# First norm of a hybrid transformer block: spread weight row read from PSUM, products without a use during waits, X requested ahead of the weights

## What was changed

The spread row stays in two PSUM banks (`G[2]`, `G[3]`), where `norm_scale` reads it; the copies by ScalarE and their semaphore are gone. The mean plus EPS moves from ScalarE to VectorE (`norm_mean`). VectorE's order becomes scale 0, 1, 2, low 0, scale 3, low 1, 2, 3. The transposes of a tile wait for each half by itself. TensorE runs products whose result nobody reads: in the first layer 7 ahead of the spread and 3 behind it (128 columns), in the second 16 ahead of it and 14 behind it (512 columns, `keep_warm`), where the spread now also waits for `summed_up`. The transpose of the parameter rows moves from ahead of the first unit to its third tile, and ScalarE's copy of it behind all high parts. In the first layer all four tiles of X are requested ahead of the first weight unit, with the identity matrix behind the second tile.

```diff
+WARM_FIRST, WARM_SECOND = 7, 3
@@ the requests at the start
             sp.dma_start(X[:, 0, :], x[0, 0:P, :]).then_inc(x_in[0], 16)
             gain_rows(0)
-            sp.dma_start(ident[:, :], identity).then_inc(pre_i, 16)
             for t in range(1, TT):
-                if t == TT - 1:
-                    first_units(0, [0])
                 sp.dma_start(X[:, t, :], x[0, t * P:(t + 1) * P, :]).then_inc(x_in[t], 16)
-            first_units(0, range(1, RAW_SLOTS))
+                if t == 1:
+                    sp.dma_start(ident[:, :], identity).then_inc(pre_i, 16)
+            first_units(0, range(RAW_SLOTS))
             parameters(0)
@@ TensorE
             def spread_gain(one):
                 pe.wait_ge(gain_in, 16)
                 for a in range(2):
-                    nc.tensor.matmul(G[a][:, :], one, mix_gain[0:1, a * 512:(a + 1) * 512], start=True,
+                    nc.tensor.matmul(G[2 + a][:, :], one, mix_gain[0:1, a * 512:(a + 1) * 512], start=True,
                                      stop=True).then_inc(gain_spread, 1)
 
+            def warm_ones(n):
+                for _ in range(n):
+                    nc.tensor.matmul(G[0][:, 0:P], o_rows[:, 1, 1, :], o_rows[:, 1, 1, :], start=True, stop=True)
+
             def norm_turn(t):
-                pe.wait_ge(xn_done, 2 * (t + 1))
                 if t >= 2:
                     pe.wait_ge(nlo_done, 2 * (t - 1))
                 for a in range(2):
+                    pe.wait_ge(xn_done, 2 * t + a + 1)
                     bank = banks[4 + 2 * (t % 2) + a]
...
-                spread_gain(ones[0:1, :].bitcast(F32) if l else o_rows[0:1, 1, 1, :])
-                if l == 0:
+                if l:
+                    keep_warm(16)
+                    pe.wait_ge(summed_up, l)
+                    spread_gain(ones[0:1, :].bitcast(F32))
+                    keep_warm(14)
+                else:
+                    warm_ones(WARM_FIRST)
+                    spread_gain(o_rows[0:1, 1, 1, :])
+                    warm_ones(WARM_SECOND)
                     pe.wait_ge(pre_i, 16)
                 norm_turn(0)
                 norm_turn(1)
-                pe.wait_ge(par, 16 * 6)
-                nc.tensor.transpose(G[TT - 1][:, 0:N_ROWS], prow[:, :],
-                                    ident[0:N_ROWS, 0:N_ROWS]).then_inc(par_turned, 1)
                 for c in range(len(P_CHUNKS)):
                     def between(u, t, c=c):
                         if c == 0 and u == 0:
                             if 1 <= t < TT - 1:
                                 norm_turn(t + 1)
+                            if t == TT - 2:
+                                pe.wait_ge(par, 16 * 6)
+                                pe.wait_ge(xn_done, 2 * TT)
+                                nc.tensor.transpose(G[TT - 1][:, 0:N_ROWS], prow[:, :],
+                                                    ident[0:N_ROWS, 0:N_ROWS]).then_inc(par_turned, 1)
                             if t == TT - 1:
                                 pe.wait_ge(pcol_ready, 1)
@@ ScalarE, norm_squares
                                      accum_out=row_ss[:, 0, t:t + 1]).then_inc(ss_act, 1)
-                act.wait_ge(ss_act, t + 1)
-                nc.scalar.activation(row_ms[:, 0, t:t + 1], row_ss[:, 0, t:t + 1], ACT.Copy, scale=1.0 / D_MODEL,
-                                     bias=EPS).then_inc(ms_done, 1)
@@ ScalarE, order
                 for t in range(3):
-                    if t == (0 if l else 1):
-                        for a in range(2):
-                            act.wait_ge(gain_spread, a + 1)
-                            nc.scalar.activation(mix_gain[:, a * 512:(a + 1) * 512], G[a][:, :],
-                                                 ACT.Copy).then_inc(gain_ready, 1)
                     norm_squares(t)
                 norm_hi(0)
                 norm_squares(3)
                 norm_hi(1)
+                for t in range(2, TT):
+                    norm_hi(t)
                 act.wait_ge(par_turned, 1)
                 nc.scalar.activation(pcol[:, :], G[TT - 1][:, 0:N_ROWS], ACT.Copy).then_inc(pcol_ready, 1)
-                for t in range(2, TT):
-                    norm_hi(t)
@@ VectorE
+            def norm_mean(t):
+                v.wait_ge(ss_act, t + 1)
+                nc.vector.tensor_scalar(row_ms[:, 0, t:t + 1], row_ss[:, 0, t:t + 1], 1.0 / D_MODEL, EPS, ALU.mult,
+                                        ALU.add).then_inc(ms_done, 1)
+
             def norm_scale(t):
                 v.wait_ge(rs_done, t + 1)
                 for a in range(2):
                     cols = slice(a * 512, (a + 1) * 512)
+                    if t == 0:
+                        v.wait_ge(gain_spread, a + 1)
                     nc.vector.scalar_tensor_tensor(xn[:, t, cols], X[:, t, cols], row_rs[:, 0, t:t + 1],
-                                                   mix_gain[:, cols], ALU.mult, ALU.mult).then_inc(xn_done, 1)
+                                                   G[2 + a][:, :], ALU.mult, ALU.mult).then_inc(xn_done, 1)
@@ VectorE, order
-                v.wait_ge(gain_ready, 2)
+                norm_mean(0)
                 norm_scale(0)
+                norm_mean(1)
                 norm_scale(1)
+                norm_mean(2)
+                norm_scale(2)
                 norm_lo(0)
-                norm_scale(2)
+                norm_mean(3)
+                norm_scale(3)
                 norm_lo(1)
-                norm_scale(3)
                 norm_lo(2)
                 norm_lo(3)
```

More of the change, by code:

```diff
@@ L465, in hybrid_block @@
         gain_spread = sem("gain_spread")
-        gain_ready = sem("gain_ready")
         hi_by_left = sem("hi_by_left")
@@ L559, in hybrid_block @@
         w_known = sem("w_known")
-        early_sems = [par, row_par, gain_in, x_gained, gain_spread, gain_ready, hi_by_left, *raw_in, split_hi, split_done, unit_used, par_turned, pcol_ready,
+        early_sems = [par, row_par, gain_in, x_gained, gain_spread, hi_by_left, *raw_in, split_hi, split_done, unit_used, par_turned, pcol_ready,
                       lam_summed, lam_exped, gains_ready, ss_act, ss_dve, ms_done, rs_done, xn_done, nt_done,
```

## What the kernel has to compute

```python
def rms_norm(x, g):
    xf = x.astype(jnp.float32)
    y = xf * lax.rsqrt(jnp.mean(xf * xf, axis=-1, keepdims=True) + EPS)
    return (y * g.astype(jnp.float32)).astype(x.dtype)

def reference(x, ..., norm_mix_g, w_in, ...):
    for l in range(DEPTH):
        h = rms_norm(x, norm_mix_g[l])
        x = x + hybrid_mixer(h, ..., w_in[l], ...)      # begins with proj = h @ w_in
        h = rms_norm(x, norm_ffn_g[l])
        x = x + hier_moe(h, ...)
    return x
```

## Baseline

| | before |
|---|---|
| time, median of 3 runs | 1382.76 us (1381.83 to 1383.62) |
| profiled execution, own time | 1381.07 us |
| its span | 1379.3 us |
| TensorE (PE) busy | 1343.1 us, 97% |
| VectorE (DVE) busy | 924.2 us, 67% |
| GpSimd (POOL) busy | 787.7 us, 57% |
| ScalarE (ACT) busy | 597.7 us, 43% |
| chain that ended last | PE 88%, DVE 6%, ACT 2%, issue 2% |

### Profiler output for the unedited kernel

How to read it: one execution, slowest core, us unless ns; L and a number is a source line. 1 busy time by engine, 2 the same in 40 slices (tenths; PEclk the granted TensorE clock), 3 DMA queues, 4 the chain that set the end, 5 groups by cost and what they waited for, 6 DMA issues and landing times.

```text
span 1379.3 us, 19995 instructions
## 1 busy us (share of the span) xinstructions
PE 1343.1 (97%) x6992; PEld 1054.8 (76%) x6992; DVE 924.2 (67%) x2021; ACT 597.7 (43%) x1248; POOL 787.7 (57%) x599
## 2 busy tenths in 40 slices
PE   7999999999999999999889999999999999999997
PEld 5888877777777877778577888777777778777784
DVE  4587866646684357999547787665566842599983
ACT  4423334343433145777453432433334321477771
POOL 4566644454445665768655576455444457557783
PEclk9999999999999999999889999999999999999999
DMA  5436422223221579999632242222222127699994
GB/s 156 132 100 174 123 73 85 61 80 105 79 74 62 192 283 344 365 372 363 137 124 77 61 137 78 79 78 73 78 95 91 62 77 270 238 381 370 362 341 101
DMA packets 115067, 225.35 MB, mean 163 GB/s; under 512 B 18667, under 2 KB 28325, under 8 KB 114959
## 3 DMA queue, kind: packets, MB, share of 16 engines
q1 hardware_dynamic: 102526, 198.64, 42.5%
q0 software_dynamic: 9936, 16.81, 5.3%
q10 hardware_dynamic: 2496, 8.52, 1.6%
HBM read 216.52 MB, written 31.25 MB: 180 GB/s over the span
## 4 chain that ended last, share of the span: by engine, by line
PE 88%; DVE 6%; ACT 2%; issue 2%; POOL 1%; DMA 1%; POOLq 0%; SPq 0%; ACTq 0%; DVEq 0%
PE bank L996 23%; PE bank L998 22%; PE bank L997 22%; PE bank L1192 4%; PE bank L1313 3%; PE bank L1204 3%; PE bank L1225 3%; PE bank L1273 2%; PE bank L1215 1%; PE bank L1146 1%; DVE probs L2065 1%; POOL w_lo L847 1%; PE bank L1021 1%; PE bank L1283 1%; PE bank L1332 1%
## 5 line engine op out<-in xcount | busy, mean ns | idle before, releaser
L841 POOL TENSOR_SCALAR w_hi<-raw 128x1024 fp32r<-128x1024 f32 (+2 forms) x142 | 149.1, 1050 | 408.9 <-PE bank L998 405.7
L847 POOL TENSOR_TENSOR w_lo<-raw,w_hi 128x512 fp32r<-128x512 f32 (+2 forms) x288 | 359.3, 1268 | 16.4 <-ACT w_hi L1776 4.6
L997 PE MATMUL bank<-w_hi,hT_lo 128*128 128x512 f32 (+2 forms) x696 | 259.1, 372 | 0.0
L996 PE MATMUL bank<-w_lo,hT_hi 128*128 128x512 f32 (+2 forms) x576 | 216.0, 375 | 1.8 <-DVE hT_lo L1880 1.0
L998 PE MATMUL bank<-w_hi,hT_hi 128*128 128x512 f32 (+2 forms) x576 | 212.2, 368 | 0.0
L996 PE MATMUL bank<-hT_lo,w_hi 128*128 128x512 f32 x384 | 159.5, 415 | 0.0
L998 PE MATMUL bank<-hT_hi,w_hi 128*128 128x512 f32 x384 | 150.8, 393 | 0.0
L997 PE MATMUL bank<-hT_hi,w_lo 128*128 128x512 f32 x384 | 150.1, 391 | 0.0
L997 PEld LDWEIGHTS bank<-w_hi,hT_lo 128*128 128x128 f32 x696 | 131.7, 189 | 20.4
L996 PEld LDWEIGHTS bank<-w_lo,hT_hi 128*128 128x128 f32 x576 | 108.9, 189 | 21.1 <-issue 1.9
L998 PEld LDWEIGHTS bank<-w_hi,hT_hi 128*128 128x128 f32 x576 | 108.9, 189 | 17.9
(11 more groups left out here) (367 smaller groups left out, 2910.5 us busy)
## 6 DMA issues: line engine op xcount, KB each, us to landing
raw<-in_w_gate SPq DMA_DIRECT2D x48, 512.0 KB, 3.8
work<-in_w_ff_gate SPq DMA_DIRECT2D x46, 512.0 KB, 6.6
work<-in_w_ff_up SPq DMA_DIRECT2D x46, 512.0 KB, 9.0
work<-in_w_ff_down SPq DMA_DIRECT2D x23, 1024.0 KB, 9.7
raw<-in_w_in SPq DMA_DIRECT2D x40, 512.0 KB, 3.6
raw<-in_w_branch SPq DMA_DIRECT2D x24, 512.0 KB, 3.7
w_lo_raw<-in_w_ff_down SPq DMA_DIRECT2D x10, 1024.0 KB, 9.6
X<-in_w_ff_gate SPq DMA_DIRECT2D x20, 512.0 KB, 5.9
```

What stands on the lines that cost most here:

```text
L841: nc.gpsimd.tensor_scalar(w_hi[:, two, :, 0:w], raw[:, slot, :, 0:w], 1.0, 0.0, ALU.mult, ALU.add).then_inc(split_hi, 1)
L847: last = nc.gpsimd.tensor_tensor(w_lo[:, two, kk, 0:w], raw[:, slot, kk, 0:w], w_hi[:, two, kk, 0:w].bitcast(F32), ALU.subtract)
L996: nc.tensor.matmul(out_ap, s_hi, m_lo, start=start, stop=False)
L997: nc.tensor.matmul(out_ap, s_lo, m_hi, start=False, stop=False)
```

## A guess before measuring

At each layer's first norm no engine is full; a chain through ScalarE, GpSimd and VectorE sets the end. Terms -2.2 + 1.1 = -1.1 us, with perhaps 0.3 more from earlier squares, gave 1381.4 us, range 1378.8 to 1383.8.

## Timing with the edit

About level: a run takes 0.18% more time than it did.

| | before | changed |
|---|---|---|
| time, median of 20 runs each | 1382.51 us (1381.16 to 1384.65) | 1384.35 us (1383.73 to 1387.56) |
| ratio | | 1.0018, 95% interval 1.0012 to 1.0024 |
| span of the profiled execution | 1379.3 us | 1383.3 us |
| last low part of the first layer's norm ends | 21.70 us from the start | 21.37 us |
| last low part of the second layer's norm ends | 16.8 us behind the request for X | 19.9 us behind it |

The account below looks back on a forecast made before the run.

Parts of the forecast that it names:

- The first layer was to win 2.2 us: First layer's norm: the last low part, ended at 21.70 us before, was expected at about 19.5 us, 2.2 us won.
- The first steps: First layer's start: copies go, first tile scaled about 2 to 3 us earlier, low part of weights ready at about 13 us.
- The mis-sized term: First layer, VectorE's scales and low parts behind the weights' low part: last low part at about 19.5 us, before 21.70.
- The sum: First layer's reckoning of VectorE's scales and low parts: about 1.3 us a pair, plus the wait for the fourth root.
- The second layer was to lose 1.1 us: Second layer's norm: low 1 behind scale 3 and its root; last low part from 703.29 to near 704.4 us.
- its late root: Second layer, fourth root, for scale 3: expected to move from 697.41 to about 698.4 us, its mean standing behind low 0.
- the squares were to start earlier, for 0.3 us: Squares on ScalarE, freed of the mean: earlier starts may add 0.3 us of gain, outside the main sum.
- The products without a use were to lie in the wait for X and cost nothing: Second layer, TensorE: the warm products fit into the wait for X, at a cost of nothing.
- What is won or lost in the two norms was to stay in the time: After each layer's first norm TensorE is nearly always busy, so gains or losses there should stay in the kernel's time.

## Review

### Why the prediction was wrong

**The main cause.** The change put the scaling of tile 2 ahead of the low part of tile 0 on VectorE, and the scaling of tile 3 ahead of the low part of tile 1. With only this order put back, and all else of the change kept, the kernel took 1379.94 us (ratio to the kernel before 0.9982, interval 0.9973 to 0.9992), where the whole change took 1384.35 us (1.0018, interval 1.0012 to 1.0024). The low part is what TensorE's first products wait for; the scaled tiles 2 and 3 are not wanted until TensorE has done products of earlier tiles, since their transposes stand in its queue among those. So the order made early what nobody waited for and late what everything waited for. In the second layer TensorE stood idle for 2.76 us ahead of its first product, its granted clock fell from 1.00 to 0.50 in that wait, and the eight transposes of tile 2 took 1.91 us, where they took 1.04 us before and 1.03 us with the old order put back. The last low part there ended 19.9 us behind the request for X, where it was 16.8 us before the change and 16.65 us with the old order in the changed kernel.

**The first layer was to win 2.2 us; it won 0.3 us.** The first steps came as forecast: the copies of the spread row left the path, the first tile was scaled from 6.5 us on and not from 9.2 us, and the low part of the weights was ready 0.9 us earlier, although requested behind all of X. The mis-sized term is what follows: the last low part was put at about 19.5 us, and ended at 21.37. The sum counted VectorE's own row of scales and low parts, and that row did run nearly packed, from 11.45 to 19.05 us. It put nothing for TensorE: the last low part then waited 1.02 us for the copy of the last transposes, which came late because TensorE had waited 2.11 us for the first low part and worked on at a granted clock of 0.50. How the loss divides between order and clock isn't shown in this layer, since the clock had fallen before that wait, at about 8.3 us, and the traces differ there even where the code is the same. With the old order put back the last low part ended at 19.54 us, in a trace whose clock stayed up. Of two traces that both kept it up behind the first product, the one with the scaling of tile 3 ahead of the low part of tile 1 ended 1.5 us later (21.02 us).

**The second layer was to lose 1.1 us; it lost 3.1 us.** The prediction saw that the low part of tile 1 would stand behind the scaling of tile 3 and its late root; this root began 1.6 us later than before, counted from the request for X, where 1.0 us was forecast. It put nothing for the low part of tile 0 behind the scaling of tile 2, and nothing for TensorE's clock. By the rows, 1.6 us of the 3.1 are there at TensorE's first product, which began 12.47 us behind the request and not 10.84. The other 1.5 us come behind it, where the transposes of tile 2 and the products of tile 1 ran at a granted clock of 0.50, and at 1.00 before. That is not a matter of adding two delays: with either swap undone alone the second layer still took 20.0 or 19.7 us, since a wait of 2.76 or 2.63 us remained at one tile or the other, and the clock went to 0.50 in it or just behind it. Only with both undone was the longest wait 0.79 us, and the clock stayed at 1.00 from the first transposes on. That the wait brings the clock down is read from these traces; no run changed the wait alone. The page "TensorE: Matmul & The Clock Gate" of the Trainium skill, under "What's actually happening", says that the array's clock is gated by how busy it has been recently, between a half and the full rate; the traces agree with these two levels, 0.50 and 1.00. That idling is behind each fall they don't show, as the last section tells.

**Without the mean on ScalarE the squares were to start earlier, for 0.3 us; the mean on VectorE cost more than that.** In the second layer the first square waited for X: it began 3.26 us behind the request, and 3.35 us before the change. On VectorE a mean waits in the queue for the scale ahead of it, and the root on GpSimd waits for the mean, so VectorE stood 0.66 to 0.69 us ahead of the scaling of tiles 1, 2 and 3 in the second layer. With the mean back on ScalarE and the new order kept, the kernel took 1382.71 us (1.0001, interval 0.9991 to 1.0011), just apart from the whole change (1.0018, from 1.0012). With the old order as well it took 1379.51 us (0.9986, interval 0.9976 to 0.9996), no better than with the old order alone: there the means of tiles 2 and 3 run ahead of a low part, and their roots are hidden beside it. So the placement of the mean is a second, smaller part of the cause, and a cost shows only together with the new order.

**The products without a use were to lie in the wait for X and cost nothing: right for the changed kernel.** Without any of them it took 1385.92 us (1.0023, interval 1.0013 to 1.0034), not less. With them the clock was up at the second layer's first transposes (1.00 in the trace, 0.50 before the change), and it fell in TensorE's idle time behind these transposes. They don't always fit into the wait, though. With the old order and the mean on ScalarE, the clock fell while they ran: the 14 behind the spread took 5.08 us and not 3.47, the transposes came after them, and VectorE stood 0.87 us ahead of the first low part. What they cost or give with the old order wasn't measured.

**What is won or lost in the two norms was to stay in the time: right.** With the old order put back the two norms end 2.2 and 0.15 us earlier than before the change, 2.3 us together, and the median is 2.3 us under that of the kernel before. Over all seven kernels this sum lies within 1.3 us of the difference of the medians; for the change itself it is 2.8 us against 1.8. The span of a single profile isn't good for this: the stretch between the two norms took between 664.8 and 666.8 us whatever was changed. What the 2.3 us come from (the row in PSUM, the halves, X requested first) wasn't taken apart.

### What to carry to other kernels

On an engine that works in order, a step that another engine waits for goes ahead of a step whose result isn't wanted yet; read on the consumer's queue which of the two it will ask for first. A tiny step that starts a chain over another engine (a mean whose root is taken elsewhere) is put ahead of a long step that can hide the round trip, not behind it. Products that only warm TensorE showed no gain here while its real work began with a wait of more than 2 us: look for idle times between the warming and the work before paying for it.

### What was unexpected of the hardware

In the second layer TensorE's granted clock fell to 0.50 in or soon after each longer wait for a low part: within the two waits of 2.76 us, 0.2 us after the end of the one of 2.63 us, 1.2 us after the one of 2.82 us (mean on ScalarE, new order) and 1.4 us after the one of 2.11 us (no products without a use). It stayed at 1.00 where the waits were 0.79, 0.56 and 0.35 us. So here the short waits cost only themselves, and the long ones were paid for twice. But the clock fell also where TensorE didn't wait: with the old order, with the mean on ScalarE, and with both, it went to 0.50 between 687.9 and 690.3 us, in the midst of the products without a use, with TensorE busy throughout. What brings it down there, no run shows.

Scaling beside GpSimd got cheaper with the weight row in PSUM. While GpSimd split weights, a pair of scales took 1.91 and 2.07 us with the row in SBUF and 1.40 us with it in PSUM, the same as without GpSimd (1.41 us); GpSimd's own pair took 2.02 us beside the one and 1.58 us beside the other. The page "SBUF — State Buffer" of the Trainium skill, under "Who interferes with whom", says that a VectorE instruction with two inputs from SBUF contends with a GpSimd instruction that reads SBUF, and that one with at most one such input doesn't, outside the modes that use two ports; these numbers agree.

In the first microseconds the column of the granted clock reads 1.00 in the trace before, though 16 transposes took 3.75 us there, as long as 16 at 0.50 in the second layer (3.67 us). So at the start of a trace the lengths of the records tell the clock, and not the column.
